# Last feed-forward of a two-block transformer: weight pieces at eight different offsets, and down-projection products in other column and product orders

## The chip, the cores and the metric

The kernel runs on one core of a Trainium2 chip. The metric is the device time of one execution in microseconds (us). Single instructions are given in nanoseconds (ns) where that reads better. TensorE multiplies matrices (PE in the profile; its weight loads are listed apart as PEld), ScalarE is ACT, VectorE is DVE, GpSimd is POOL, and SP issues most transfers.

## The reference

Two transformer blocks on 256 tokens of width 2048, all in float32. The change touches the end of the second block, its gated feed-forward with 5632 hidden units, which reads in the reference:

```
def _conv_ffn(h, w_up, conv_w, conv_b, w_down):
    g, u = jnp.split(h @ w_up, 2, axis=-1)
    T = g.shape[1]
    pad = CONV_W // 2
    gp = jnp.pad(g, ((0, 0), (pad, pad), (0, 0)))
    g = sum(gp[:, j:j + T] * conv_w[j] for j in range(CONV_W)) + conv_b
    return (jax.nn.silu(g) * u) @ w_down
...
        h2 = _modulate(_rmsnorm(x, norm2_w[l]), sh2, s2)
        x = x + g2 * _conv_ffn(h2, w_up[l], conv_w[l], conv_b[l], w_down[l])
...
    return _rmsnorm(x, final_w)
```

## The kernel before

Activations lie transposed: 128 features on the partitions, the 256 tokens (T) in a row of 1024 bytes. A product in float32 quality is made of three cheaper products of type float32r. Every weight block W (128x128) and every activation X is split into a high part and a low rest, and W·X is summed in PSUM (the accumulator memory) as W_high·X_high (line 1182), W_high·X_low (line 1183) and W_low·X_high (line 1184). In each product the weight block (512 bytes of a partition) is loaded into the array, also when it is the same block as before, and then the 256 columns of the activation (1024 bytes) stream through it. So there are as many weight loads as products.

Weights come in tiles of up to 2048 columns into `ring` (four slots), by transfers that SP issues. A tile is cut into pieces of four blocks (PB = 4, 512 columns; in the down projection 4, 4 and 3 blocks). For each piece ACT copies the high part from `ring` into one of eight slots (DEEP = 8) of the feed-forward's `WF` (called w_parts_ff in the profile), in `high`; DVE then writes the low rest over the piece's place in `ring` (called ring_low there), in `low`, and raises `lo_ready`. TensorE waits for `lo_ready` once for each piece, in `piece`, and makes its 12 (or 9) products. The last one raises `piece_used`, which gives the slot back to ACT, or `acc_full`, which gives the bank of PSUM to its reader. Piece number q of a stage lies in slot q mod 8.

The up projection has 88 tiles of 4 pieces, so 4224 products with 16 blocks of input. The down projection is `down_tiles`: a loop of four turns `i`, in each of which four output blocks `n` = 0 to 3 are made of 12 pieces (44 blocks, 132 products) each. That is 16 output blocks, 192 pieces and 2112 products, 528 for each value of `n`. Its activation is `hidden`, where each of the 44 blocks has its high half (HH) and its low half (HL) behind one another, 1024 bytes each.

Where the operands lie matters for the change. The change and the notes below count the bytes within one partition:

- `ring` begins at byte 32896 and its blocks are 512 bytes apart, so every W_low begins at 128 beyond a multiple of 512.
- `hidden`, and the x_high and x_low of the up projection, begin at 192 beyond a multiple of 512, and each row is 1024 bytes long.
- `WF` begins at byte 210176, and its slots are 2048 bytes apart, so every W_high begins at 256 beyond a multiple of 512. (`APART` is the 64 bytes by which such pools stand off the activations.)

In this text **distance** is where a weight block begins less where the streamed activation begins, both taken within 512 bytes: +64 for W_high and -64 for W_low in this stage. In the projection after the second attention (heads_high, w_parts_out) the activation begins at 320, so the distances are -64 and -192. In the value projections (`split_values`, lines 1265 to 1268) the roles are turned round: the activation (at 192) is loaded, and the 256 columns that stream are weights, twice W_high (at 256) and once W_low (at 128). In a part of the second block's input projection, 512 tokens' columns stream through a block with the same three lines and the same distances as in the feed-forward.

Of the kernel before, what the change touches and what calls it, by code (L numbers as in the profile page):

```python
# [14 lines left out]
P = 128  # L15
T = 256
# [31 lines left out]
FF = 5632 // P  # L48

RING = 4  # L50
BANKS = 4
U = 8
PIECES = 4
APART = 64 / 1024
DEEP = 2 * PIECES
# [20 lines left out]
PB = 4  # L76
# [12 lines left out]
OUTS = {}  # L89
# [56 lines left out]
def before(name, what):  # L146

    ahead = NORMS[:NORM_AT[name]]
    if what == "squares":
        return sum(max(1, n[1] // 4) for n in ahead)  # L150
    if what == "scaled":
        return sum(n[1] for n in ahead)
    return sum(n[1] for n in ahead if n[4])


class Chain:


    def __init__(self, eng, sem):
        self.eng, self.sem, self.n, self.turn = eng, sem, 0, None  # L160
# [27 lines left out]
def build_program(nc, A, out):  # L188
    with ExitStack() as ctx:
# [26 lines left out]
        ring_low = nc.alloc_sbuf_tensor_at("ring_low", [P, RING, D], F32R, offset=nc.lookup_mloc("ring").addr)[:]  # L216

        def split_room(name, kb, *shape):

            return nc.alloc_sbuf_tensor_at(name, [P, *shape], F32R, offset=arena_at + int(kb * 1024))[:]  # L220
        ps = ctx.enter_context(nc.psum_tensor("ps", [P, 8, 512], F32))
# [113 lines left out]

        hidden_both = split_room("hidden", 32, FF, 2, T)
        HH, HL = hidden_both[:, :, 0, :], hidden_both[:, :, 1, :]
        WF = split_room("w_parts_ff", 120 + APART, DEEP, PB * P)

        gp = [const[:, 264 * j:264 * j + T + 2] for j in range(2)]  # L340
        gc = [const[:, 528 + T * j:528 + T * (j + 1)] for j in range(2)]
# [798 lines left out]
        def _(pe):  # L1140
            mm = nc.tensor.matmul
# [30 lines left out]
                                 ring[:, slot, (at + k) * P:(at + k + 1) * P], start=(k == 0), stop=(k == n - 1))  # L1172
                return ins

            def piece(to, parts, m, wait, slot, at, first, n, high, low, k_all):

                pe.wait_ge(lo_ready, wait)
                for b in range(n):
                    k = first + b
                    w_high = parts[:, m, b * P:(b + 1) * P]  # L1180
                    w_low = ring_low[:, slot, (at + b) * P:(at + b + 1) * P]
                    mm(to, w_high, high(k), start=(k == 0), stop=False)  # L1182
                    mm(to, w_high, low(k), start=False, stop=False)  # L1183
                    ins = mm(to, w_low, high(k), start=False, stop=(k == k_all - 1))  # L1184
                return ins
# [89 lines left out]
            for k in range(KC):  # L1275
                pe.wait_ge(x1_ready, k + 1)
                for j in range(PIECES):
                    pe.wait_ge(lo_ready, 16 + SPLIT["qk"] + PIECES * k + j + 1)
                    for t in range(PB):
                        u = PB * j + t  # L1280
                        to, cols = ps[:, u // 2, (u % 2) * T:(u % 2 + 1) * T], slice(t * P, (t + 1) * P)
# [4 lines left out]
                        ins = mm(to, w_low, XH1[:, k, :], start=False, stop=(k == KC - 1), skip_group_check=True)  # L1286
# [141 lines left out]
            for i in range(NBLK // 2):  # L1428
                for n in range(2 * OHB):
# [4 lines left out]
                    for q in range(OHT):  # L1434
                        ins = mm(ps[:, 4 + j, q * P:(q + 1) * P], oh1[j][:, q, :], oh2[j][:, q, :],
                                 start=True, stop=True)
# [150 lines left out]
            for s in range(32 + 1):  # L1587
# [7 lines left out]
                if s in (19, 21):  # L1595
                    b = (s - 19) // 2
# [26 lines left out]
                up_tiles(i, 0)  # L1623
            pe.wait_ge(hid_done, 1)

            def down_tiles(i, last=False):

                for n in range(4):
                    pe.wait_ge(acc_free, i * 4 + (OUTS["down"] + n + 1))
                    for p in range(12):  # L1630
                        blocks_n = PB if p % 3 < 2 else 3
                        ins = piece(ps[:, (OUTS["down"] + n) % BANKS, 0:T], WF, (12 * n + p) % DEEP,
                                    i * 48 + (16 + SPLIT["down"] + 12 * n + p + 1),
                                    p // 3, PB * (p % 3), 11 * (p // 3) + PB * (p % 3), blocks_n,
                                    lambda k: HH[:, k, :], lambda k: HL[:, k, :], FF)
                        ins.then_inc(piece_used if p < 11 else acc_full, 1)
                    if last and n == 3:
                        sum_added("f2", X)
                        for c in range(ADDED, KC):
                            sum_squares("f2", c, c - 8, X, last=(c == KC - 1))  # L1640
# [832 lines left out]
```

## Time and profile before

| | |
|---|---|
| time, median of 3 runs | 3602.2 us (3599.53 to 3604.54) |
| the profiled execution | 3599.3 us |
| its span, first to last instruction | 3597.6 us |
| TensorE's granted clock, mean | 0.991 |
| the up projection's products | 2860.9 to 3340.2 us |
| the down projection's products | 3342.7 to 3582.1 us |

The span and the profiled execution's own time differ by 1.7 us, which lies outside the instructions. Intervals below are taken from the starts of successive products; the duration that the profile gives one product (276 ns) is its way through the array, and overlaps the next ones.

### The profile page before, as it was taken

What the parts mean: (1) busy time and instruction counts of PE and PEld (TensorE: products, weight loads), DVE (VectorE), ACT (ScalarE), POOL (GpSimd) and SP (SyncE); (2) the same over time, 40 slices, a digit from 0 to 9 for tenths busy, and PEclk for the clock granted to TensorE, in tenths of its full rate; (3) what the DMA queues carried; (4) which work ended last, traced back from release to release, by engine and by line L of the source; (5) the groups of instructions that cost most, each with busy time, mean ns of one, the idle gap of its engine ahead of it and who ended that gap; (6) DMA issues with size and microseconds to landing.
All of it is one profiled execution on the core that took longest, in us unless ns stands there. A gap on an engine that the chain in (4) does not pass through costs nothing.

```text
span 3597.6 us, 70310 instructions
## 1 busy us (share of the span) xinstructions
PE 3491.2 (97%) x27342; PEld 3337.9 (93%) x27342; DVE 2541.8 (71%) x4337; ACT 1731.0 (48%) x3177; POOL 116.1 (3%) x209
## 2 busy tenths in 40 slices
PE   6899999999999999999999999999998999999998
PEld 6898889898899999999999999988966999999998
DVE  7976535888658797878787888943356776767555
ACT  4531113546855454545445445742155655555444
POOL 0001000000100000000000000000000000000000
PEclk9999999999999999999999999999999999999999
DMA  9979876654666868687877777532211455555554
GB/s 404 406 265 366 341 280 221 252 183 152 223 252 237 315 241 313 249 303 250 303 264 298 268 282 295 197 129 88 91 45 37 172 195 193 194 191 195 177 192 161
DMA packets 118196, 829.40 MB, mean 231 GB/s; under 512 B 13104, under 2 KB 13232, under 8 KB 26800
## 3 DMA queue, kind: packets, MB, share of 16 engines
q1 hardware_dynamic: 88416, 619.20, 47.5%
q0 software_dynamic: 29520, 206.58, 15.1%
q8 instruction: 181, 2.97, 0.3%
q14 instruction: 79, 0.65, 0.0%
HBM read 806.86 MB, written 16.78 MB: 229 GB/s over the span
## 4 chain that ended last, share of the span: by engine, by line
PE 88%; DVE 6%; ACT 2%; DMA 2%; issue 1%; POOL 0%; SPq 0%; DVEq 0%; ACTq 0%
PE ps L1182 23%; PE ps L1184 23%; PE ps L1183 23%; PE ps L1157 9%; DVE arena L1749 2%; PE ps L1265 1%; PE ps L1267 1%; PE ps L1268 1%; ACT arena L615 1%; DVE ring_low L1739 1%; DMA gates_scratch<-arena 1%; PE ps L1581 1%; DMA gates_scratch<-cb 1%; PE ps L1209 0%; PE ps L1211 0%
## 5 line engine op out<-in xcount | busy, mean ns | idle before, releaser
L615 ACT ACTIVATE w_parts<-ring 128x512 fp32r<-128x512 f32 x1288 | 791.7, 630 | 909.3 <-PE ps L1184 671.0
L1739 DVE TENSOR_TENSOR ring_low<-ring,w_parts 128x512 fp32r<-128x512 f32 x1288 | 831.6, 687 | 390.4 <-ACT w_parts L615 345.8
L1184 PE MATMUL ps<-x_high,ring_low 128*128 128x256 f32 (+1 forms) x3840 | 1081.2, 282 | 0.0
L1184 PEld LDWEIGHTS ps<-x_high,ring_low 128*128 128x128 f32 x3840 | 720.8, 188 | 7.7
L1182 PE MATMUL ps<-x_high,w_parts 128*128 128x256 f32 (+1 forms) x2464 | 701.8, 285 | 1.7 <-DVE ring_low L1739 1.0
L1183 PE MATMUL ps<-x_low,w_parts 128*128 128x256 f32 (+1 forms) x2464 | 700.6, 284 | 0.0
L1739 DVE TENSOR_TENSOR ring_low<-ring,w_parts_ff 128x512 fp32r<-128x512 f32 (+1 forms) x544 | 356.8, 674 | 197.8 <-ACT w_parts_ff L615 190.2
L1182 PE MATMUL ps<-at_high,w_parts 128*128 128x256 f32 x1792 | 494.6, 276 | 0.0
L1183 PE MATMUL ps<-at_low,w_parts 128*128 128x256 f32 x1792 | 494.6, 276 | 0.0
L1184 PE MATMUL ps<-at_high,ring_low 128*128 128x256 f32 x1792 | 494.6, 276 | 0.0
L615 ACT ACTIVATE w_parts_ff<-ring 128x512 fp32r<-128x512 f32 (+1 forms) x544 | 332.7, 619 | 317.2 <-PE ps L1184 254.5
L1182 PEld LDWEIGHTS ps<-x_high,w_parts 128*128 128x128 f32 x2464 | 462.7, 188 | 9.3 <-issue 1.1
L1183 PEld LDWEIGHTS ps<-x_low,w_parts 128*128 128x128 f32 x2464 | 462.5, 188 | 8.2
L1182 PE MATMUL ps<-x_high,w_parts_ff 128*128 128x256 f32 x1376 | 379.8, 276 | 0.0
L1183 PE MATMUL ps<-x_low,w_parts_ff 128*128 128x256 f32 x1376 | 379.8, 276 | 0.0
L1157 PE MATMUL ps<-arena,ring 128*128 128x256 f32 (+1 forms) x1536 | 343.4, 384 | 0.6 <-ACT arena L615 0.6
L1182 PEld LDWEIGHTS ps<-at_high,w_parts 128*128 128x128 f32 x1792 | 336.4, 188 | 0.0
L1183 PEld LDWEIGHTS ps<-at_low,w_parts 128*128 128x128 f32 x1792 | 336.4, 188 | 0.0
L1184 PEld LDWEIGHTS ps<-at_high,ring_low 128*128 128x128 f32 x1792 | 336.4, 188 | 0.0
L1157 PEld LDWEIGHTS ps<-arena,ring 128*128 128x128 f32 x1536 | 290.2, 190 | 47.7 <-issue 9.1
L615 ACT ACTIVATE arena<-ps 128x256 f32<-128x256 f32 (+2 forms) x310 | 133.2, 436 | 332.5 <-PE ps L1157 249.5
L1183 PEld LDWEIGHTS ps<-x_low,w_parts_ff 128*128 128x128 f32 x1376 | 258.3, 188 | 0.0
(288 smaller groups left out, 6306.4 us busy)
## 6 DMA issues: line engine op xcount, KB each, us to landing
ada<-in_ada POOLq DMA_DIRECT2D x144, 1024.0 KB, 7.1
ring<-in_peer_down SPq DMA_DIRECT2D x128, 1024.0 KB, 4.9
ring<-in_peer_up SPq DMA_DIRECT2D x128, 1024.0 KB, 5.9
ring<-in_w_in SPq DMA_DIRECT2D x102, 1024.0 KB, 6.6
ring<-in_w_up SPq DMA_DIRECT2D x88, 1024.0 KB, 4.8
ring<-in_w_down SPq DMA_DIRECT2D x64, 704.0 KB, 4.0
arena<-in_ada SPq DMA_DIRECT2D x32, 1024.0 KB, 7.8
arena<-in_ada POOLq DMA_DIRECT2D x16, 1024.0 KB, 7.5
```

Source lines behind the costliest of these rows:

```text
L615: return nc.scalar.activation(*a, **k)
L1157: ins = mm(to, ring[:, slot % RING, (at + k) * P:(at + k + 1) * P], moving(k), start=(k == 0), stop=(k == n - 1))
L1182: mm(to, w_high, high(k), start=(k == 0), stop=False)
L1183: mm(to, w_high, low(k), start=False, stop=False)
L1184: ins = mm(to, w_low, high(k), start=False, stop=(k == k_all - 1))
L1265: mm(to, high[:, k, tok], w_high, start=(k == 0 and tb % 2 == 0), stop=False, skip_group_check=True)
L1267: mm(to, low[:, k, tok], w_high, start=False, stop=False, skip_group_check=True)
L1268: ins = mm(to, high[:, k, tok], w_low, start=False, stop=(k == KC - 1), skip_group_check=True)
L1581: ins = mm(ps[:, 7, (u % 2) * P:(u % 2 + 1) * P], vv[:, kb, h * P:(h + 1) * P], wt2[u % 2][:, kb * P:(kb + 1) * P], start=(kb == 0), stop= ...
L1739: vv.tensor_tensor(ring_low[:, slot, cols], ring[:, slot, cols], parts[:, m, 0:w].bitcast(F32), ALU.subtract).then_inc(lo_ready, 1)
L1749: vv.tensor_tensor_reduce(ada0[r % 4], ada0[r % 4], cb[:, 0, :], 1.0, 0.0, ALU.mult, ALU.add, mod1[:, 16 * j + k:16 * j + k + 1]).then_inc ...
```

## The change

Three things are changed in the last feed-forward, and nothing elsewhere.

1. The eight slots of `WF` get eight offsets. Slot m begins `ff_at[m]` bytes further than before, with 0, 256, 320, 384, 448, 496, 512 and 528 bytes for the slots 0 to 7. The distances of W_high to the activation, within 512 bytes, become +64, -192, -128, -64, 0, +48, +64 and +80. This holds for the up projection and for the down projection. ACT and DVE write and read the same slots through the same class `Slots`.
2. In the down projection the output blocks `n` = 1 and `n` = 3 stream their columns in another order, and write PSUM in the same order: a run of 16 columns (64 bytes) of the row's first half, then 16 of its second half, and so on (`n` = 1), or runs of 8 columns (32 bytes) in turn (`n` = 3).
3. For `n` = 2 the 12 products of a piece are grouped: four W_high·X_high, four W_high·X_low, four W_low·X_high. For `n` = 0 all is as before.

```diff
+class Slots:
+    def __init__(self, room, begins):
+        self.room, self.begins = room, begins
+
+    def __getitem__(self, key):
+        _, m, cols = key
+        return self.room[:, self.begins[m] + cols.start:self.begins[m] + cols.stop]
...
-        WF = split_room("w_parts_ff", 120 + APART, DEEP, PB * P)
+        ff_at = [0, 256, 320, 384, 448, 496, 512, 528]
+        WF = Slots(split_room("w_parts_ff", 120 + APART, DEEP * PB * P + 132),
+                   [512 * m + ff_at[m] // 4 for m in range(DEEP)])
...
-            def piece(to, parts, m, wait, slot, at, first, n, high, low, k_all):
+            def piece(to, parts, m, wait, slot, at, first, n, high, low, k_all, grouped=False):
                 pe.wait_ge(lo_ready, wait)
+                if grouped:
+                    for b in range(n):
+                        mm(to, parts[:, m, b * P:(b + 1) * P], high(first + b), start=(first + b == 0), stop=False)
+                    for b in range(n):
+                        mm(to, parts[:, m, b * P:(b + 1) * P], low(first + b), start=False, stop=False)
+                    for b in range(n):
+                        ins = mm(to, ring_low[:, slot, (at + b) * P:(at + b + 1) * P], high(first + b), start=False,
+                                 stop=(first + b == k_all - 1))
+                    return ins
...
+            def ordered(n, x):
+                if n == 1:
+                    return x.rearrange("p (a b c) -> p b a c", a=2, c=16)
+                if n == 3:
+                    return x.rearrange("p (a b c) -> p b a c", a=2, c=8)
+                return x
...
-                        ins = piece(ps[:, (OUTS["down"] + n) % BANKS, 0:T], WF, (12 * n + p) % DEEP,
+                        ins = piece(ordered(n, ps[:, (OUTS["down"] + n) % BANKS, 0:T]), WF, (12 * n + p) % DEEP,
                                     i * 48 + (16 + SPLIT["down"] + 12 * n + p + 1),
                                     p // 3, PB * (p % 3), 11 * (p // 3) + PB * (p % 3), blocks_n,
-                                    lambda k: HH[:, k, :], lambda k: HL[:, k, :], FF)
+                                    lambda k: ordered(n, HH[:, k, :]), lambda k: ordered(n, HL[:, k, :]), FF,
+                                    grouped=(n == 2))
```

On TensorE, where output block `n` = 1 of the down projection begins, the program before has plain rows of 256 columns:

```order
L1629 REGISTER_ALU
L1177 REGISTER_ALU
L1182 MATMUL ps<-hidden,w_parts_ff 128x256
L1183 MATMUL ps<-hidden,w_parts_ff 128x256
L1184 MATMUL ps<-hidden,ring_low 128x256
```

At the same place the changed program has the same three products with their columns in 8 pairs of runs of 16:

```order
L1659 REGISTER_ALU
L1190 REGISTER_ALU
L1204 MATMUL ps<-hidden,w_parts_ff 128x8x2x16
L1205 MATMUL ps<-hidden,w_parts_ff 128x8x2x16
L1206 MATMUL ps<-hidden,ring_low 128x8x2x16
```

Nothing moved there; only the shape of what is streamed and written differs. On TensorE again, the first piece of output block `n` = 2 reads before:

```order
L1182 MATMUL ps<-hidden,w_parts_ff 128x256
L1183 MATMUL ps<-hidden,w_parts_ff 128x256
L1184 MATMUL ps<-hidden,ring_low 128x256
L1182 MATMUL ps<-hidden,w_parts_ff 128x256
L1183 MATMUL ps<-hidden,w_parts_ff 128x256
L1184 MATMUL ps<-hidden,ring_low 128x256
```

and in the changed program, between the waits of this piece and of the next:

```order
L1190 REGISTER_ALU
L1193 MATMUL ps<-hidden,w_parts_ff 128x256 x4
L1195 MATMUL ps<-hidden,w_parts_ff 128x256 x4
L1197 MATMUL ps<-hidden,ring_low 128x256 x4
L1190 REGISTER_ALU
```

The same 12 products stand there, by kind instead of by block; the last is still one of W_low, so what gives the slot back comes at the same place.

## Rows read from the trace of the kernel before

**Rows 1.** The page: span, busy time by engine, chain that ended last by engine.

```profile
span 3597.6 us, 70310 instructions
PE 3491.2 (97%) x27342; PEld 3337.9 (93%) x27342; DVE 2541.8 (71%) x4337; ACT 1731.0 (48%) x3177; POOL 116.1 (3%) x209
PE 88%; DVE 6%; ACT 2%; DMA 2%; issue 1%; POOL 0%; SPq 0%; DVEq 0%; ACTq 0%
```

**Rows 2.** Waits, down projection (3343 to 3598): who, for whom, us, times, longest.

```profile
DVE ring_low L1739 <- ACT w_parts_ff L615: 96.1, 146, 1.9
ACT w_parts_ff L615 <- PE ps L1184: 59.5, 105, 3.3
...
PE ps L1182 <- DVE ring_low L1739: 2.2, 1, 2.2
```

**Rows 3.** Waits, up projection (2860 to 3343).

```profile
ACT w_parts_ff L615 <- PE ps L1184: 195.0, 295, 0.7
...
PEld ps L1182 <- DVE ring_low L1739: 2.4, 1, 2.4
```

**Rows 4.** Tile w_parts_ff: count, ns min/median/max, first and last start.

```profile
L1182 PE MATMUL ps<-x_high,w_parts_ff x1376: 276/276/337, 2872.4 to 3340.0; 128*128 128x256 f32 x197
...
L1182 PE MATMUL ps<-hidden,w_parts_ff x704: 276/276/384, 3342.7 to 3581.9; 128*128 128x256 f32 x176
```

**Rows 5.** Instructions in order of time, PE alone, end of the down projection.

```profile
3582.14 0.28 PE L1184 MATMUL ps<-hidden,ring_low 128*128 128x256 f32 x1
```

**Rows 6.** The same, products and (PEld) weight loads, within the down projection.

```profile
3450.22 0.28 PE L1184 MATMUL ps<-hidden,ring_low 128*128 128x256 f32 x1
3450.33 0.28 PE L1182 MATMUL ps<-hidden,w_parts_ff 128*128 128x256 f32 x1
...
3450.22 0.19 PEld L1182 LDWEIGHTS ps<-hidden,w_parts_ff 128*128 128x128 f32 x1
3450.33 0.19 PEld L1183 LDWEIGHTS ps<-hidden,w_parts_ff 128*128 128x128 f32 x1
```

**Rows 7.** In order of time: a value projection, where weights stream.

```profile
228.20 0.28 PE L1265 MATMUL ps<-w_parts,x_high 128*128 128x256 f32 x1
...
229.26 0.28 PE L1265 MATMUL ps<-w_parts,x_high 128*128 128x256 f32 x1
```

**Rows 8.** In order of time: input projection, 512 columns a product.

```profile
2408.95 0.39 PE L1182 MATMUL ps<-x_high,w_parts 128*128 128x512 f32 x1
...
2411.03 0.39 PE L1182 MATMUL ps<-x_high,w_parts 128*128 128x512 f32 x1
```

**Rows 9.** Groups by line, 2300 to 2860: count, busy us, mean ns, idle before.

```profile
L1265 PE MATMUL ps<-w_parts,x_high 128*128 128x256 f32 x256 | 73.5, 287 | 0.0
...
L1182 PE MATMUL ps<-x_high,w_parts 128*128 128x512 f32 x176 | 69.3, 394 | 0.0
...
L1182 PE MATMUL ps<-x_high,w_parts 128*128 128x256 f32 x144 | 39.8, 277 | 1.0 <-DVE ring_low L1739 1.0
```

**Rows 10.** Groups by line, input projection (2400 to 2450), weight loads.

```profile
L1182 PEld LDWEIGHTS ps<-x_high,w_parts 128*128 128x128 f32 x70 | 13.2, 188 | 2.8
```

**Rows 11.** In order of time: the down projection's first products after the wait.

```profile
3342.94 0.28 PE L1183 MATMUL ps<-hidden,w_parts_ff 128*128 128x256 f32 x1
...
3344.59 0.28 PE L1182 MATMUL ps<-hidden,w_parts_ff 128*128 128x256 f32 x1
```

**Rows 12.** In order of time: two restarts of the first projection.

```profile
46.88 0.28 PE L1285 MATMUL ps<-x_low,w_parts 128*128 128x256 f32 x1
...
48.16 0.28 PE L1284 MATMUL ps<-x_high,w_parts 128*128 128x256 f32 x1
...
76.69 0.28 PE L1285 MATMUL ps<-x_low,w_parts 128*128 128x256 f32 x1
76.81 0.28 PE L1286 MATMUL ps<-x_high,ring_low 128*128 128x256 f32 x1
76.93 0.28 PE L1284 MATMUL ps<-x_high,w_parts 128*128 128x256 f32 x1
77.04 0.28 PE L1285 MATMUL ps<-x_low,w_parts 128*128 128x256 f32 x1
```

**Rows 13.** Windows of 100 us in the down and the up projection.

```profile
3450.00:3550.00 100.00, 100.00 (x885) 100.00 (x884) 55.47 (x90) 50.44 (x83) 0.00 (x0) 1.00 0.57 192
...
3000.00:3100.00 100.00, 100.00 (x885) 100.00 (x884) 70.31 (x130) 57.48 (x97) 0.00 (x0) 1.00 0.57 197
```

## The prediction

> **What bounds the kernel now.** I read the page first. PE is busy for 97% of a span of 3597.6 us and makes 88% of the chain that ended last [rows 1]. Then the waits of the two stages that the change touches. In the down projection ACT waits for PE (59.5 us in all) and DVE for ACT (96.1 us), while PE waits once, 2.2 us at the stage's start [rows 2]. In the up projection it is the same, with one wait of TensorE's, 2.4 us by its first weight load [rows 3]. So everyone waits for TensorE, the pieces lie ready ahead of it, and what changes the interval between two of its products changes the end one for one. Nothing else in this change can: ACT's and DVE's copies keep their number and size.
>
> The interval itself is the question. From the first product of the down projection, at 3342.7 [rows 4], to the last, at 3582.14 [rows 5], 2112 products start, so one every 239.4/2111 = 113.4 ns. In the up projection W_high·X_high starts 1376 times from 2872.4 to 3340.0 [rows 4], with two products between, so 467.6/(3·1375) = 113.4 ns as well. The granted clock was 1.00 there, 885 products in 100 us in both stages [rows 13], the higher level of 2.4 GHz; 256 columns at one a cycle would be 106.7 ns. The 6.7 ns above that, over the 6336 products of both stages, are 42 us: that is all the time this change could touch.
>
> Who holds the interval at 113.4? Three rows answer. In the down projection a weight load starts with the product before it (both at 3450.22), and the product that uses the load starts 0.11 later, at 3450.33, together with the next load [rows 6]. The product's own way through the array takes 276 ns in the median, which is also the least of all 704 [rows 4]: the stream of columns is not held up at all. And weight loads take 188 ns also where they have time to spare, beside products of 512 columns every 231 ns [rows 10, 8]. I read this as an interval set by the chain load, product, next load, with the streaming fully inside it.
>
> **The same products elsewhere are slower.** That floor is not always reached. In the value projections, where the roles of weights and activation are turned round, 9 products take 229.26 - 228.20 = 1.06 us, 117.8 ns each [rows 7], and the stream itself lengthens: 287 ns in the mean against 277 in the other form of the same stretch [rows 9]. With 512 columns it is 2.08 us for 9, 231.1 ns each [rows 8], where 213.3 would be the columns alone. After a wait the down projection itself begins with 14 intervals in 1.65 us, 117.9 ns [rows 11], and only then falls to 113.4. In the first projection such a restart lasts 11 intervals of 116.4 ns in one case, and in another a single one of 0.12 before the rest run at 0.11 [rows 12]. So there is a settled state, 113.4, and an unsettled one some 4.5 ns slower, and a stage finds the settled one after 1 to 14 products. In every settled stage all weight blocks of a kind have one fixed distance to the stream. Distances that I can call safe are those seen in settled stages: +64, -64 and -192.
>
> **The change part by part.**
>
> *Eight offsets.* 352 pieces of the up and 192 of the down projection make 544, 68 for each slot, and 6336/8 = 792 products for each. Slots 0 and 6 keep +64; slots 1 (-192) and 3 (-64) have distances that were seen settled. New are slot 2 (-128), slot 7 (+80), slot 4 (0: the block and the stream begin in the same place) and slot 5 (+48, where the first 64 bytes of both overlap in part). No row prices these. Bound below: nothing, if 128, 80 and 48 bytes are as good as 64. Bound above: they run unsettled. I take slots 4 and 5 as unsettled, because all rows at the floor have at least 64 bytes between the two, and slots 2 and 7 as settled: 2·792 products · 4.5 ns = 7.1 us. Behind every slot 5 comes slot 6, whose products settle again; by the two restarts [rows 12] that costs between 0.12 - 0.113 = 7 ns and 11·(116.4 - 113.4) = 33 ns, for 68 passages 0.5 to 2.2 us; I take 1.4. Together 8.5 us. With slots 2 and 7 as well it is 15.7 us, and with every product of both stages unsettled 6336·4.5 = 28.5 us.
>
> *Column order, n = 1 and n = 3.* 1056 products. The stream is not what holds the interval, since 276 is its least value [rows 4], so a better order can give back nothing while the load's chain stays at 0.11 [rows 6]. Value: 0. Bound below: if the floor came from the stream after all, 1056·(113.4 - 106.7) = 7.1 us gained. Bound above: the unsettled interval for all, 1056·4.5 = 4.8 us lost, or the price of broken rows (rival C).
>
> *Grouping, n = 2.* 528 products, as many loads as before, since each product has its load already (27342 of each, [rows 1]). The last of a piece is still one of W_low, so slots come free at the same time. Value 0, bounds ±528·4.5 ns = ±2.4 us.
>
> *Covers.* Should PE be slower, ACT and DVE only wait longer. Should it be faster, the pieces lie ready: ACT is busy for 50 and DVE for 55 us of 100 in the down projection [rows 13].
>
> Sum: 3599.3 + 8.5 + 0 + 0 = 3607.8 us against the profiled execution's own 3599.3. The median of the runs shown, 3602.2, is 2.9 above that execution, so I say 3610.5 for the median.
>
> **What the skill says against this.** The rows show one product held back with no other engine waiting on it [rows 7, 11]; no row shows a reason. The Trainium skill (SBUF — State Buffer, "two separate sides" and the table of paths) gives TensorE a second independent read port for weight loads and says that PE never waits on anyone for SBUF. By that rule offsets cost nothing, and the sum would be rival A's. The unsettled 117.8 speaks for a hindrance inside TensorE's own two reads, which that rule does not foresee.
>
> **The rivals.**
>
> *A: the settled state holds (0.40).* The distance does not matter once a stage has settled: three different ones were seen at the same 113.4. Against it stands the turned-round form, which with the same ±64 stays at 117.8 for its whole stage [rows 7]. Time: 3602.2, with at most 2 us around it for the settling at piece changes.
>
> *B: my forecast (0.42).* Some slots leave the settled state, 3610.5; its own range is 3606 (slot 4 alone: 792·4.5 = 3.6 us) to 3631 (all products).
>
> *C: broken rows cost by themselves (0.12).* With columns in runs of 16 and 8, both the read and the write to PSUM jump, 16 and 32 runs for a product. No row here has such a stream. If each run cost one cycle of 2.4 GHz, 0.42 ns, this would be 528·(16 + 32)·0.42 ns = 10.6 us and 3612.8 us; if a broken row halved the pace, 1056·106.7 ns = 113 us. It decides from 7.2 us, or 6.8 ns a product. The row that all this is nearest to is the whole-row product, so I hold the dear end unlikely.
> The Trainium skill (Advanced Engine Details and Errata, "Memory Cachelines") says that PSUM has lines of 8 bytes and that any non-contiguous access pattern significantly slows matmuls; runs of 32 bytes fill such lines whole. By its sentence taken literally this rival would be the forecast. No row here shows it.
>
> *D: faster (0.06).* The place is the load's chain: if its 0.11 holds some hindrance by the stream, an order in which the stream stays away from the load, or a slot far enough off, would start the products earlier. For the two ordered blocks alone the limit is 7.1 us, which is about what can't be told apart; so it decides only if slots gain as well, at 7.2 us over 6336 products, 1.1 ns each. Half of the slots at half of the 6.7 ns would give 3168·3.35 = 10.6 us and 3591.6. Against it: 188 ns for a load whatever runs beside it [rows 10], and 276 as the least value of the stream.
>
> **How the numbers follow.** A measurement of this kernel tells about 0.2%, 7.2 us, from no change. Slower: B lies above that in most of its range, 0.36 of 0.42, and C in 0.11 of 0.12. Same: A, what is left of B and C, together 0.47. Faster: 0.06. The forecast is B's 3610.5. The range leaves out D and the dear ends of B and C: 3600 to 3624.
>
> **What the profile after would show.** Right: in the up projection, at unchanged code, the products of pieces in slots 4 and 5 start about 118 ns apart and last over 276 ns, those in slots 0, 1, 3 and 6 start 113 apart but for a few; the down projection's output blocks 0 and 2 show the same, and blocks 1 and 3 no less. A is right if all starts in the up projection stay at 113.4 and the stage at 479 us. C shows as a longer interval in blocks 1 and 3 alone, more in 3 than in 1; D as intervals under 113. Wrong altogether would be the reading that the stream is not the limit, if blocks 1 or 3 fell towards 107, or that only TensorE matters, if PE began to wait for `lo_ready`.

## The result and the profile after

The changed kernel takes 3632.2 us in the median of three runs (3632.03 to 3635.05) against 3602.2 before: a ratio of 1.0086, with a 95% interval of 1.0063 to 1.0109. It is slower by some 30 us. The forecast was 3610.5 and its range ended at 3624. The profiled execution took 3635.05 us with a span of 3633.3.

The page of the changed kernel, the lines that answer to [rows 1], and its waits of TensorE from 2860 to 3618, which answer to [rows 2, 3]:

```profile
span 3633.3 us, 70310 instructions
PE 3526.0 (97%) x27342; PEld 3371.1 (93%) x27342; DVE 2545.1 (70%) x4337; ACT 1730.9 (48%) x3177; POOL 116.1 (3%) x209
PE 89%; DVE 6%; DMA 2%; ACT 2%; issue 1%; POOL 0%; SPq 0%; DVEq 0%; ACTq 0%
```

```profile
PE ps L1204 <- DVE ring_low L1770: 2.2, 1, 2.2
PE ps L1231 <- DVE x_low L1738: 1.0, 1, 1.0
```

TensorE still waits for nobody but at the start of each stage, as before: the instructions are as many, and PE is busy for 35 us more. The windows of 100 us (columns: length, then busy time and count of PE, PEld, DVE, ACT and POOL, then granted clock, share and GB/s of the transfers) answer to [rows 13]:

```profile
3100.00:3200.00 100.00, 100.00 (x856) 100.00 (x855) 67.90 (x125) 55.88 (x95) 0.00 (x0) 1.00 0.53 187
3400.00:3500.00 100.00, 100.00 (x840) 100.00 (x839) 52.32 (x83) 45.17 (x76) 0.00 (x0) 1.00 0.56 186
```

Where 885 products started in 100 us at the full clock, it is now 856 in the up and 840 in the down projection. The tile w_parts_ff (count, least/median/greatest ns, first and last start), beside [rows 4]:

```profile
L1204 PEld LDWEIGHTS ps<-x_high,w_parts_ff x1376: 187/188/192, 2878.5 to 3361.7; 128*128 128x128 f32 x197
L1204 PE MATMUL ps<-x_high,w_parts_ff x1376: 276/280/309, 2878.6 to 3361.8; 128*128 128x256 f32 x197
...
L1204 PE MATMUL ps<-hidden,w_parts_ff x528: 276/283/415, 3364.6 to 3617.6; 128*128 128x256 f32 x176
...
L1193 PE MATMUL ps<-hidden,w_parts_ff x176: 274/279/287, 3397.5 to 3600.9; 128*128 128x256 f32 x176
```

A weight load still takes 188 ns in the median. The product, whose median was its least value of 276 before, is now 280 and 283. The ends of products are modelled in the profile, so this only suggests that the stream of columns is what is held up; the intervals between starts below do not depend on it. How this depends on the slot is seen where one piece ends and the next begins. These are the first products of three successive pieces of the up projection in order of time, in the slots 1, 2 and 3:

```profile
3104.91 0.28 PE L1204 MATMUL ps<-x_high,w_parts_ff 128*128 128x256 f32 x1
...
3106.27 0.28 PE L1204 MATMUL ps<-x_high,w_parts_ff 128*128 128x256 f32 x1
...
3107.70 0.28 PE L1204 MATMUL ps<-x_high,w_parts_ff 128*128 128x256 f32 x1
```

The 12 products of slot 1 take 1.36 us, 113.3 ns each; those of slot 2 take 1.43 us, 119.2 ns each. Averaged over all tiles but the first two (344 pieces; worked out from the starts in the trace, each interval from a product's start to the next product's start), the up projection reads:

| slot | distance of W_high | before, ns | after, ns |
|---|---|---|---|
| 0 | +64 | 113.5 | 116.5 |
| 1 | -192 | 113.3 | 113.7 |
| 2 | -128 | 113.3 | 119.2 |
| 3 | -64 | 113.3 | 117.6 |
| 4 | 0 | 113.3 | 118.3 |
| 5 | +48 | 113.3 | 117.6 |
| 6 | +64 | 113.3 | 116.7 |
| 7 | +80 | 113.3 | 117.6 |

In slots 0 and 6 the interval lies between 115.8 and 121.7 ns for the first 7 products, is 114.2 at the eighth and 113.3 after that (the last of slot 6, which leads to slot 7's first product, is 117.5): they settle, as [rows 11, 12] did after a wait, and each follows an unsettled slot. Slot 1 begins settled, as slot 0 left it. The means of slots 2, 3, 4, 5 and 7 stay at 117.6 ns or more to the end of the stage.

The sum. From the first product of the up projection to the first of the down projection it is 3364.58 - 2866.98 = 497.6 us (before 481.8), 15.8 more. The down projection takes 253.3 us (before 239.4), 13.8 more. Together 29.6. The rest of the 35.7 us between the two spans lies ahead of the change: the up projection began 6.1 us later, in a program that is the same up to there. In the other traces of this study it began anywhere from 2859.2 to 2866.6 us, so this is the spread of single executions.

1.5 us of the down projection's 13.8 are the clock. Windows at its beginning (same columns as above):

```profile
3364.58:3365.60 1.02, 1.02 (x8) 1.02 (x9) 1.02 (x3) 0.00 (x0) 0.00 (x0) 1.00 0.98 398
3365.80:3368.40 2.60, 2.60 (x14) 2.60 (x13) 2.60 (x5) 0.63 (x1) 0.00 (x0) 0.50 0.04 8
```

The granted clock fell to 0.50, the level of 1.2 GHz, after the wait between the stages, and 15 intervals were 213 ns long. The trace of before has the same wait and no such fall; several of the experiments have it. It is seen at offsets that settle (all at 256) and at offsets that do not (all at 16), and is missing from others of both kinds, so it is kept out of the intervals below. What brings it was not looked for.

### The profile page after: what moved, and what is told of

Same layout as the page of the kernel before. It is cut to its first block, busy times and chain, and to the rows that moved or that the text cites. A ratio compares the mean times of both kernels' runs of the same rounds, so it can differ in the third digit from the quotient of the medians.

```text
span 3633.3 us, 70310 instructions
## 1 busy us (share of the span) xinstructions
PE 3526.0 (97%) x27342; PEld 3371.1 (93%) x27342; DVE 2545.1 (70%) x4337; ACT 1730.9 (48%) x3177; POOL 116.1 (3%) x209
## 4 chain that ended last, share of the span: by engine, by line
PE 89%; DVE 6%; DMA 2%; ACT 2%; issue 1%; POOL 0%; SPq 0%; DVEq 0%; ACTq 0%
PE ps L1204 22%; PE ps L1206 22%; PE ps L1205 22%; PE ps L1170 9%; DVE arena L1780 2%; PE ps L1287 1%; PE ps L1289 1%; PE ps L1290 1%; DVE ring_low L1770 1%; ACT arena L628 1%; PE ps L1457 1%; PE ps L1438 1%; PE ps L1603 1%; PE ps L1193 1%; PE ps L1195 1%
```

## The experiments

Four theories were in play by the end. **P (place),** called D in the first expectations: an interval belongs to the distance of W_high. **M (mixing):** it belongs to the change of place from piece to piece. **J (jump):** what counts is the difference between the places of W_high and W_low. **H (history):** one layout can have two steady states, and how it is entered decides. **L (layout)** is the rival of H: the rows of hidden lie otherwise than those of x_high and x_low. R and W, for the column orders, are explained where they come in. All intervals below are means at full clock, worked out from the starts in each trace. Where no ratio is given, a kernel was run once (all slots at +384: four times).

### The parts apart

*The offsets alone* (no column orders, nothing grouped):

```diff
-                if n == 1:
-                    return x.rearrange("p (a b c) -> p b a c", a=2, c=16)
-                if n == 3:
-                    return x.rearrange("p (a b c) -> p b a c", a=2, c=8)
                 return x
...
-                                    grouped=(n == 2))
+                                    grouped=False)
```

> Part 1 of the change alone: the eight slots at their eight offsets, every output block of the down projection with plain columns and products block by block. In the changed kernel the up projection took 15.8 us longer than before and the down projection 13.8 us. If the parts add up, this kernel has the whole loss of the up projection and, in all four output blocks of the down projection, the 120 ns interval that output block 0 has in the changed kernel: 15.8 + 2112 x 6.8 ns = 14 us, some 30 us in all and ratio 1.008. Rival: the column orders are what the down projection pays for (123 ns in block 3), and this kernel is at 1.006 or less.

Measured: 3624.6 us, ratio 1.0059 (1.0043 to 1.0076). The up projection is as in the changed kernel (15.8 us more), the down projection takes 7.7 us more, 116.5 to 117.5 ns in the four output blocks. So the 120 ns that block 0 had in the changed kernel is not the offsets' price: it contains the slow clock (without it, 117.1). The rival of this expectation held, as the down projection pays for the orders too.

*The orders alone:*

```diff
-        ff_at = [0, 256, 320, 384, 448, 496, 512, 528]
+        ff_at = [0] * 8
```

> Parts 2 and 3 alone: all slots at their old places, output blocks 1 and 3 with runs of 16 and 8 columns in turn, block 2 grouped. If the orders have a price of their own, block 1 keeps the 120.0 ns and block 3 the 123.1 ns that they have in the changed kernel, whatever the slot: 528 x (6.7 + 9.8) ns = 8.7 us, ratio 1.0024, and block 2 (grouped) is at 113.3. Rival: the orders only look dear because the offsets keep the stage unsettled, and with the old places all four blocks run at 113.3 and the ratio is 1.000. Second rival: grouping has a price as well, block 2 at 116 or more.

Measured: 3611.8 us, ratio 1.0023 (1.0012 to 1.0034). Windows of 12 us within output blocks 0, 1, 2 and 3 of the second turn (PE alone: length, busy with count, clock, transfers):

```profile
3413.17:3425.17 12.00, 12.00 (x108) 1.00 0.58 187
3428.20:3440.20 12.00, 12.00 (x103) 1.00 0.52 180
3444.04:3456.04 12.00, 12.00 (x108) 1.00 0.59 187
3459.01:3471.01 12.00, 12.00 (x100) 1.00 0.56 180
```

Block 1 runs at 120.0 ns in every slot and block 3 at 123.0 (122.3 to 123.4 by slot), and the grouped block 2 at 113.4. 528·(6.7 + 9.7) ns = 8.7 us; the trace's down projection is 10.3 us longer, of which some 1.5 are a fall of the clock like the one above.

The two ratios add up to 1.0082, against 1.0086 for the whole change, but within the down projection the two losses do not add. With the orders alone, blocks 1 and 3 are at 120.0 and 123.0 ns; with the offsets as well, at 120.1 and 123.1. The offsets alone cost them 4.1 ns each, and beside a broken read that cost is gone. So the changed kernel's 13.8 us are 7.7 for the offsets, 4.6 that the orders add to them, and 1.5 for the clock.

### The column orders: the read or the write, and the length of a run

These two kernels have the old places and the grouped block 2. *Only the read ordered,* the write to PSUM plain (the tokens of blocks 1 and 3 come out in another order):

```diff
-                        ins = piece(ordered(n, ps[:, (OUTS["down"] + n) % BANKS, 0:T]), WF, (12 * n + p) % DEEP,
+                        ins = piece(ps[:, (OUTS["down"] + n) % BANKS, 0:T], WF, (12 * n + p) % DEEP,
```

> Slots at their old places; in output blocks 1 and 3 only the reading of the activation is in runs of 16 and 8 columns, PSUM is written in plain order (so the tokens of these output blocks come out in another order; the work is the same). Block 2 grouped. Theory R: the price of the orders is in the read, where the stream meets the weight load; block 1 at 120.0 ns and block 3 at 123 as in the run with the orders alone. Theory W: it is the broken write to PSUM; both at 113.3.

*Only the write ordered,* the read plain (tokens again in another order):

```diff
-                                    lambda k: ordered(n, HH[:, k, :]), lambda k: ordered(n, HL[:, k, :]), FF,
+                                    lambda k: HH[:, k, :], lambda k: HL[:, k, :], FF,
```

> The counterpart: the activation is read in plain order, PSUM is written in runs of 16 and 8 columns (tokens of blocks 1 and 3 again in another order). Theory R: 113.3 ns in blocks 1 and 3. Theory W: 120.0 and 123. If each side has a part, the two runs share the 6.7 and 9.7 ns between them.

The same four windows, first with the read ordered, then with the write ordered:

```profile
3411.11:3423.11 12.00, 12.00 (x108) 1.00 0.62 189
3426.14:3438.14 12.00, 12.00 (x102) 1.00 0.56 180
3441.98:3453.98 12.00, 12.00 (x108) 1.00 0.59 189
3456.95:3468.95 12.00, 12.00 (x100) 1.00 0.55 180
```

```profile
3408.34:3420.34 12.00, 12.00 (x108) 1.00 0.61 187
3423.30:3435.30 12.00, 12.00 (x108) 1.00 0.59 186
3438.26:3450.26 12.00, 12.00 (x108) 1.00 0.60 187
3453.22:3465.22 12.00, 12.00 (x108) 1.00 0.57 185
```

The whole kernels took 3613.4 and 3603.9 us. Theory R, that the price is in the read, is right without remainder. Reading in runs gives intervals of 120.0 and 123.0 ns; writing PSUM in runs of 16 or 8 columns, theory W, costs nothing (113.3 in all blocks).

*Other lengths,* at the old places, read and write ordered, in blocks 1, 2 and 3, nothing grouped:

```diff
                 if n == 1:
-                    return x.rearrange("p (a b c) -> p b a c", a=2, c=16)
+                    return x.rearrange("p (a b c) -> p b a c", a=2, c=64)
+                if n == 2:
+                    return x.rearrange("p (a b c) -> p b a c", a=2, c=32)
                 if n == 3:
-                    return x.rearrange("p (a b c) -> p b a c", a=2, c=8)
+                    return x.rearrange("p (a b c) -> p b a c", a=2, c=4)
```

> Slots at their old places, read and write both ordered, with runs of 64 columns in output block 1, 32 in block 2 and 4 in block 3; nothing grouped. If each jump costs something (2, 4 ... times 0.42 ns), the interval falls with longer runs: below 113.3 + 1 at 64 (4 runs, hidden in the slack), about 115 at 32, and 130 or more at 4 (64 runs). If it is the meeting of stream and load, with runs of one half in turn, that counts, the interval does not grow steadily with the number of runs, and 64 and 32 columns may be as dear as 16, at about 120.

| columns in a run | 256 (plain) | 64 | 32 | 16 | 8 | 4 |
|---|---|---|---|---|---|---|
| jumps in a product | 0 | 3 | 7 | 15 | 31 | 63 |
| interval, ns | 113.3 | 113.3 | 119.2 | 120.0 | 123.0 | 126.8 |

The kernel took 3614.1 us. Windows of 12 us in its blocks 1, 2 and 3 (64, 32 and 4 columns in a run):

```profile
3425.78:3437.78 12.00, 12.00 (x108) 1.00 0.57 185
3440.74:3452.74 12.00, 12.00 (x103) 1.00 0.56 180
3456.48:3468.48 12.00, 12.00 (x97) 1.00 0.54 180
```

Neither expectation holds alone. From 7 to 15 jumps the interval grows by only 0.8 ns, though from 3 to 7 it grew by 5.9: one price for every jump does not make that step. A stream that has left the settled state would (119.2 is also what slot 2 shows in the changed kernel), but that is not shown. From 15 to 63 jumps it keeps growing, by 0.19 and then 0.12 ns a jump. That the broken read costs both by where it meets the load and by its jumps fits all six numbers, but the two were not separated. All these orders take two halves of a row in turn; no other order was tried.

### The places

From here on every kernel has plain orders and nothing grouped, as with the offsets alone above; the cuts show what else differs.

*All slots at one place,* here for 384 bytes; 256, 16, 320 and 448 likewise:

```diff
-        ff_at = [0, 256, 320, 384, 448, 496, 512, 528]
+        ff_at = [384] * 8
```

> All eight slots moved by the same 384 bytes (slot 3's offset), nothing else: distance of W_high to the stream -64, the same as that of W_low, so both kinds of weight block begin at the same place within 512 bytes. Theory J (the jump): the settled state needs a difference of 128 bytes between W_high and W_low, here it is 0, so both stages stay unsettled at about 117.6 ns as slot 3 does in the changed kernel, 6336 x 4.2 ns = 27 us, ratio 1.0075. Theory D (the distance): -64 was seen settled elsewhere, so 113.3 and ratio 1.000. Theory M (mixing): what unsettles a stage is that pieces differ from one another; uniform slots settle, ratio 1.000.

> All slots moved by 256 bytes (slot 1's place, distance -192 for W_high, -64 for W_low), plain orders. In the changed kernel slot 1 was at 113.3 in the up projection in the midst of unsettled slots. Each place has its own interval: 113.3 in both stages, time as before. Mixing alone: the same. Neither says otherwise, so this run only counts against both if it is slow.

> All slots moved by 16 bytes (slot 7's place within 512, distance +80), plain orders. In the mixture slot 7 ran at 117.6 ns. Theory P (place): the interval belongs to the place, 16 bytes beyond the old one is not settled: 117.6, 27 us longer. Theory M (mixing and history): pieces that follow each other at one place settle, 113.3 and the time of before.

> All slots moved by 320 bytes (slot 2's place, distance -128), plain orders. In the mixture slot 2 ran at 119.2 ns. Theory P (place): 119 or so in both stages, 6336 x 5.9 ns = 37 us longer. Theory M (mixture): 113.3 in at least one of the stages.

> All slots moved by 448 bytes (slot 4's place, distance 0), plain orders. In the mixture slot 4 ran at 118.3 ns. Theory P: 118 or more in both stages, 6336 x 4.9 ns = 31 us or more. Theory M: 113.3 in at least one of the stages.

*The activation moved instead,* by 64 bytes, in the down projection alone:

```diff
-        hidden_both = split_room("hidden", 32, FF, 2, T)
+        hidden_both = split_room("hidden", 32 + APART, FF, 2, T)
...
-        ff_at = [0, 256, 320, 384, 448, 496, 512, 528]
+        ff_at = [0] * 8
```

> All slots at their old places; the activation of the down projection (hidden) begins 64 bytes later, so there W_high has distance 0 to the stream and W_low -128, while the two still differ by 128. Theory D: distance 0 is bad, the down projection's interval is 117 ns or more, 8 us longer or more. Theories J and M: 113.4 ns and the down projection's 239.4 us unchanged. The up projection is untouched and should be at 113.3 ns in all.

*A mixture of two places:*

```diff
-        ff_at = [0, 256, 320, 384, 448, 496, 512, 528]
+        ff_at = [0] * 4 + [256] * 4
```

> Slots 0 to 3 at their old place (+64), slots 4 to 7 moved by 256 bytes (-192), plain orders: a mixture of the two places that settle each by itself. Theory P, and the reading that only unsettled neighbours disturb a settled slot: 113.3 throughout, time of before. Theory M (each change of place costs some settling): up to 7 products of 5 ns behind each change, 136 changes, up to 4.8 us.

| distance of W_high / W_low | up, ns | down, ns | time, us |
|---|---|---|---|
| +64 / -64 (before) | 113.3 | 113.3 | 3602.2 |
| -192 / -64 | 113.3 | 113.3 | 3605.0 |
| +64 and -192 mixed / -64 | 113.3 | 113.3 | 3603.6 |
| -64 / -64 | 117.8 | 113.3 | 3628.7 (3620.4 when profiled) |
| +80 / -64 | 117.8 | 117.8 | 3631.7 |
| 0 / -64 | 117.8 | 117.8 | 3626.0 |
| -128 / -64 | 116.7 | 116.7 | 3620.0 |
| 0 / -128 (hidden moved) | as before | 119.1 | 3618.0 |

The two stages in windows of 100 us, first all slots moved by 16 bytes, then by 256, and last the down projection with hidden moved:

```profile
3100.00:3200.00 100.00, 100.00 (x852) 100.00 (x851) 67.43 (x124) 56.12 (x94) 0.00 (x0) 1.00 0.52 182
3450.00:3550.00 100.00, 100.00 (x851) 100.00 (x851) 52.67 (x84) 45.85 (x77) 0.00 (x0) 1.00 0.56 185
```

```profile
3100.00:3200.00 100.00, 100.00 (x885) 100.00 (x884) 70.36 (x130) 56.93 (x97) 0.00 (x0) 1.00 0.55 191
3450.00:3550.00 100.00, 100.00 (x885) 100.00 (x884) 55.47 (x89) 50.93 (x84) 0.00 (x0) 1.00 0.58 193
```

```profile
3450.00:3550.00 100.00, 100.00 (x842) 100.00 (x841) 52.63 (x83) 46.76 (x78) 0.00 (x0) 1.00 0.56 185
```

Sixteen bytes beyond a settled place cost 4.5 ns on every product; 256 bytes beyond it cost nothing. P is right for +80, 0 and -128 in that they do not settle where no other place is mixed in. It is wrong as a price list: -128 ran at 119.2 ns among other places and at 116.7 alone, and distance 0 at 117.8 with W_low at -64 and at 119.1 with W_low at -128. J falls: W_high and W_low differ by 128 bytes when hidden is moved, and the interval is 119.1; with no difference at all the down projection was at 113.3. M falls: two settled places may be mixed freely, with no settling at their changes.

### One layout, two states

With all slots at +384 the distances are the same in both stages, and one ran at 117.8 and the other at 113.3. Two kernels with all slots at +384 try whether a break in the rhythm, by one additional product of 512 columns, switches the state. In the up projection, at each later turn of its loop, and in the down projection, ahead of blocks 1, 2 and 3 of every turn:

```diff
             with pe.Fori(1, FF // 4) as i:
+                keep_clock(1, 6)
                 up_tiles(i, 0)
```

> All slots moved by 384 bytes as before, where the up projection ran at 117.8 ns and the down projection, with the same distances, at 113.3. Here each of the ten later turns of the up projection's loop (8 tiles, 384 products) begins with one additional product of 512 float32 columns into an unused bank, which costs some 0.9 us a turn and breaks the rhythm. Theory H (history): both intervals are steady states of the same layout and the entry decides, so after the break some or all turns run at 113.3 and the up projection gets shorter by up to 384 x 4.4 ns = 1.7 us for each such turn, though it does more. Theory L (layout: the separate rows of x_high and x_low, against the interleaved rows of hidden): every turn stays at 117.8, and the stage is 9 us longer than without the additional products.

```diff
                     pe.wait_ge(acc_free, i * 4 + (OUTS["down"] + n + 1))
+                    if n:
+                        keep_clock(1, 6)
                     for p in range(12):
```

> All slots moved by 384 bytes, where the up projection ran at 117.8 and the down projection at 113.3 with the same distances. Here the output blocks 1, 2 and 3 of every turn of the down projection begin with one additional product of 512 float32 columns. Theory H (history, two steady states of one layout): output block 0 of the first turn stays at 113.3, and behind the first additional product the stage goes over to 117.8 and stays there, 8 us longer or so beside the 12 additional products' 5 us. Theory L (the rows of hidden lie otherwise than those of x_high and x_low): 113.3 in all blocks but for a few products.

They took 3635.9 and 3644.6 us; each additional product, with its restart, cost 0.86 us. The first stayed at 117.8 in every turn of the up projection (118.8 from the first to the last product of a turn, as the first ones are slower), as theory L said. The second speaks for H, and in a place I had not planned. Here are windows in its output blocks 0 and 1 of the first turn, and then windows in the up projection and in block 0 of the kernel without breaks:

```profile
3372.00:3384.00 12.00, 12.00 (x104) 1.00 0.55 181
3386.00:3398.00 12.00, 12.00 (x104) 1.00 0.53 175
```

```profile
3100.00:3112.00 12.00, 12.00 (x104) 1.00 0.51 184
3366.00:3378.00 12.00, 12.00 (x108) 1.00 0.48 150
```

Block 0 lies ahead of the first additional product, so up to there the two programs of the down projection are the same. One runs at 117.8 ns (104 products in 12 us), the other at 113.3 (108). The one with breaks had a granted clock of 0.50 for its first products, the other did not. But that is not what decides. The kernel with breaks in the up projection has none in the down projection, and there it entered at full clock. Windows at its start:

```profile
3370.00:3371.00 1.00, 1.00 (x8) 1.00 0.93 372
3371.00:3383.00 12.00, 12.00 (x104) 1.00 0.39 129
```

It stayed at 117.8 ns through the whole stage. So the same down projection, entered twice at full clock, ran once at 113.3 and once at 117.8. That refutes L, by which it is always at 113.3. The up projection shows both intervals too. In the kernel without breaks, products of its first piece and, behind the next wait, of its second:

```profile
2863.86 0.28 PE L1232 MATMUL ps<-x_low,w_parts_ff 128*128 128x256 f32 x1
...
2864.99 0.28 PE L1233 MATMUL ps<-x_high,ring_low 128*128 128x256 f32 x1
...
2865.45 0.28 PE L1232 MATMUL ps<-x_low,w_parts_ff 128*128 128x256 f32 x1
...
2866.39 0.28 PE L1231 MATMUL ps<-x_high,w_parts_ff 128*128 128x256 f32 x1
```

Ten intervals in 1.13 us are 113 ns each; eight in 0.94 us are 117.5. So the same layout has two steady intervals, and H is right at this distance as far as that goes: an entry can leave the stage in either. What in the entry decides is open. That this kernel's four timed runs lie between 3620.4 and 3631.5 us would fit two states (2112 products at 4.5 ns are 9.5 us), but only the fastest was profiled. That a break lifts a stage back to 113.3 was not seen.

### Could other stages gain?

The two other pools of weight pieces, in the kernel before:

```diff
-        W1 = split_room("w_parts_1", 84 + APART, DEEP, PB * P)
+        W1 = split_room("w_parts_1", 84 + 7 * APART, DEEP, PB * P)
...
-        W2 = split_room("w_parts_2", 113 + APART, DEEP, PB * P)
+        W2 = split_room("w_parts_2", 113 + 3 * APART, DEEP, PB * P)
...
-        sq_ctx = [cb[:, 1, 16:16 + 4 * T].rearrange("p (a b) -> p a b", a=4), room(101, 4, T)]
+        sq_ctx = [cb[:, 1, 48:48 + 4 * T].rearrange("p (a b) -> p a b", a=4), room(101, 4, T)]
```

> The kernel before with the two other pools of weight pieces moved: that of the first block's input projections by 384 bytes (W_high at 128, like W_low), that of the second block's by 128 (W_high at 384); a scratch row beside it moves too. This asks whether the value projections (117.9 ns, 1344 products) and the products of 512 columns (231.8 ns, 528 of them) can be had cheaper. If streams that all begin at one place settle, the first block's value projection falls from 117.9 to 113.3, 576 x 4.6 ns = 2.6 us; but its other products then have the -64/-64 that was at 117.8 in the up projection, 1000 x 4.4 ns = 4.4 us lost. For the second block nothing tells which way; between -12 us and +12 us. Forecast: ratio within 1.000 +- 0.003.

Measured: ratio 0.9999 (0.9990 to 1.0009). The value projections went from 117.8 to 117.1 ns (first block) and from 117.8 to 116.7 (second), the products of 512 columns from 231.8 to 228.9, and the first block's wide products lost the settled state (median 113 to 118 ns), with the -64/-64 of the experiment above. Gains and losses cancel, and no version here beats the kernel before.

## Why the prediction was wrong, point by point

The mechanism and the sign were right: TensorE alone sets the time, there is a settled state at 113.4 ns and an unsettled one some 4.5 ns above it, and the offsets drive pieces out of the first. What failed is the step that says which distances settle. By it the term for the eight offsets was 8.5 us; it measured 23.5. The column orders, put at 0, add 4.6 us to that, and a fall of the clock that no term foresaw 1.5.

1. **"Distances that I can call safe are those seen in settled stages."** -64 had been seen settled for W_high in one projection, with W_low at -192, and for W_low in this stage, with W_high at +64. I called it safe for slot 3, where both are at -64. It ran at 117.6 ns. One distance alone does not tell, and even the pair -64/-64 can have two states.
2. **"I take slots 4 and 5 as unsettled, ... and slots 2 and 7 as settled."** The reason was that at least 64 bytes lie between. Slot 7, 16 bytes further than the settled place, is at 117.6 against slot 4's 118.3, and slot 2 at 119.2 is the worst of all. So five slots were unsettled in place of two. Two more, slots 0 and 6, paid for settling at each entry, where I had counted one: 3.2 and 3.4 ns over all of their products. For 792 products a slot that is 5 us in place of 1.4. So the term of 7.1 us for two slots and 1.4 for settling measured 23.5 us (15.8 and 7.7 with the offsets alone).
3. **The column order, put at 0 and bounded above by 4.8 us.** It measured 8.7 us alone. In the changed kernel it added only 4.4 in its two blocks, which the offsets had taken to 117.5 ns already; that this lies within the bound is luck. I argued that a stream which is not held up cannot be the limit, and so a different order gives nothing. The first half holds (no order came under 113.3). The second half failed: an order can also be dearer than the plain row. The bound took the unsettled interval of 117.9 as the greatest possible; it is 119.2 to 126.8 for reads in runs of 32 to 4 columns.
4. **Grouping, value 0:** right, 113.4 ns against 113.3.
5. **The range.** B's own range reached 3631, with all products unsettled, which is nearly what came, in part by luck: slot 1 ran settled and slots 0 and 6 did for part of their products, and the broken reads and the clock made up for them. The stated range ended at 3624, to leave out what I held for a dear end. And 3607.8 and 2.9 make 3610.7, not 3610.5, which changes nothing.

Rival C is right in its sign, a longer interval in blocks 1 and 3 and more in 3 than in 1, and its 10.6 us are near the 8.7 of the orders alone. Its price of 0.42 ns for each run was luck: by it 32 columns would cost 3.4 ns and 4 columns 26.9, and they cost 5.9 and 13.5. It named the read and the write, and only the read costs. The Trainium skill (Advanced Engine Details and Errata, "Memory Cachelines") says that a non-contiguous pattern in PSUM significantly slows matmuls; here runs of 16 and 8 columns in PSUM cost nothing, 113.3 ns, and it was the read of SBUF that cost 6.7 and 9.7 ns. The measurement decides. The Trainium skill (SBUF — State Buffer, "two separate sides" and the table of paths) gives weight loads a read port of their own and says that TensorE never waits on anyone there; here the interval depends on where the weight block lies against the stream, by up to 5.9 ns a product, which that rule does not foresee. That TensorE's own two reads hinder one another is the reading that fits: with `hidden` alone moved, and the weights and their writers where they were, the interval went from 113.3 to 119.1. No run shows it directly. Rival D is refuted as far as tried: in none of the layouts and run lengths tried did the mean interval come under 113.3 ns.

What stays open: why +64 and -192 settle and 0, -64, -128 and +80 do not, or not always; which of the two distances counts how much, as W_low was never moved by itself; and +48, which ran only in the mixture. The intervals repeat in fixed patterns (113, 119 and 121 ns in turn at distance 0), which suggests a rule, but no experiment here showed what the stream and the load share.

## What to carry to other kernels

When weights are reloaded for every product of 256 columns, the place of the weight buffer against the activation can matter: here it was worth 4% of the two stages (117.8 ns against 113.3). Measure the interval between the starts, compare it with the best stage of the same kernel, and if it is above, try another place for the buffer. Judge a place by runs with all buffers at it, in the stage itself, and by more than one, since -64/-64 gave 113.3 in one and 117.8 in another; a distance that was good elsewhere, or for a few products, says little. Keep streamed rows whole or in long runs (runs of 64 columns cost nothing, of 32 did), while the write to PSUM could be in runs of 16 or 8 columns at no cost.

## What the runs showed of the hardware that was not expected

- The same products in the same layout ran at two steady intervals, 113.3 and 117.8 ns, in different executions and in one. The granted clock at the entry does not decide between them: it was 1.00 at one entry into each.
- Sixteen bytes of offset change the interval from 113.3 to 117.8 ns over all 6336 products; 256 bytes change nothing.
- Writing PSUM in runs of 16 or 8 columns cost nothing; reading SBUF in runs of 32 to 4 columns cost 5.9 to 13.5 ns a product, and beside it the offsets' own cost was gone.
- A weight load took 187 to 189 ns in the median at every place, while the products' median, with its modelled ends, went from 276 to between 278 and 283.
